# Stick-breaking attention weights as a product of two exponentials, with the scores captured by ScalarE and masked by GpSimd

### What is the reference?

```python
z = jnp.einsum('bqhd,bkhd->bhqk', q, k).astype(jnp.float32) * (HEAD_DIM ** -0.5)
valid = k_pos[None, :] < q_pos[:, None]
log_keep = jnp.where(valid, jax.nn.log_sigmoid(-z), 0.0)
after = lax.cumsum(log_keep, axis=3, reverse=True) - log_keep
w = jnp.where(valid, jnp.exp(jax.nn.log_sigmoid(z) + after), 0.0)
return jnp.einsum('bhqk,bkhd->bqhd', w.astype(v.dtype), v)
```

### Which lines change?

The capture from PSUM becomes an exp on ScalarE, e = exp(z). GpSimd caps e and sets what lies above the diagonal to zero, in place. ScalarE takes ln(1 + e), VectorE scans, ScalarE takes exp(-sum), and VectorE multiplies the two. The order of the loops of ScalarE and VectorE changes, and the making of the additive masks goes away. The room of the old mask stays allocated.

```diff
@@ gpsimd of attend, new
+            for u in range(NU):
+                if u:
+                    pool.wait_ge(masked, 2 * u)
+                pool.wait_ge(z_taken, u + 1)
+                if u < NP:
+                    t = z[u % 3][:, 0:WP]
+                    pool.tensor_scalar(t, t, EXP_CAP, None, ALU.min).then_inc(masked, 1)
+                    pool.wait_ge(masked, 2 * u + 1)
+                    for v in (t[:, 0:1024].rearrange("p (s x) -> p s x", s=2)[:, :, 384:512],
+                              t[:, 1280:1536].rearrange("p (s x) -> p s x", s=2),
+                              t[:, 1792:2048].rearrange("p (s x) -> p s x", s=2),
+                              t[:, 2048:2560].rearrange("p (s x) -> p s x", s=2)[:, :, 128:256]):
+                        mm = pool.affine_select(out=v, in_=v, compare_op=ALU.is_gt, fill=0.0, base=0,
+                                                pattern=[[0, 2], [-1, P]], channel_multiplier=1)
+                    mm.then_inc(masked, 1)
+                else:
...
+                    pool.tensor_tensor(new, new, spread(seen16[:, :], 1, NB), ALU.mult).then_inc(masked, 1)
@@ scalar of attend
+            def grow(u):
+                act.wait_ge(z_made, u + 1)
+                if u >= 3:
+                    act.wait_ge(t_made, turn_of(u - 3) + NG)
+                if u < NP:
+                    act.activation(z[u % 3][:, 0:WP], zP[:, :], ACT.Exp, scale=SC).then_inc(z_taken, 1)
...
             def softplus(u):
-                act.wait_ge(z_taken, u + 1 if u < NP else NP + 2 * (u - NP + 1))
+                act.wait_ge(masked, 2 * u + 2)
                 if u >= 2:
-                    act.wait_ge(arg_done, u - 1)
-                t = a[u % 2][:, 0:width(u)]
-                act.activation(t, z[u % 3][:, 0:width(u)], ACT.Exp).then_inc(grown, 1)
-                act.wait_ge(grown, u + 1)
-                act.activation(t, t, ACT.Ln, bias=1.0).then_inc(soft, 1)
+                    act.wait_ge(w_done, u - 1)
+                act.activation(a[u % 2][:, 0:width(u)], z[u % 3][:, 0:width(u)], ACT.Ln, bias=1.0).then_inc(soft, 1)
 
             act.preload_act_table_set("natural_log_exp_and_others")
+            grow(0)
+            grow(1)
             softplus(0)
-            softplus(1)
             for u in range(NU):
-                act.wait_ge(arg_done, u + 1)
-                act.activation(z[u % 3][:, 0:width(u)], z[u % 3][:, 0:width(u)], ACT.Exp).then_inc(w_done, 1)
+                act.wait_ge(summed, u + 1)
+                act.activation(a[u % 2][:, 0:width(u)], a[u % 2][:, 0:width(u)], ACT.Exp, scale=-1.0).then_inc(shrunk, 1)
+                if u + 1 < NU:
+                    softplus(u + 1)
+                if u + 2 < NU:
+                    grow(u + 2)
                 for n in range(NG):
...
-                if u + 2 < NU:
-                    softplus(u + 2)
@@ vector of attend
-            def take(u):
...
             def sums(u):
...
                 dve.tensor_tensor_scan(s[:, ::-1], k[:, 0:n][:, ::-1], s[:, ::-1], 0.0, ALU.mult, ALU.add).then_inc(summed, 1)
-                dve.wait_ge(summed, u + 1)
-                dve.tensor_tensor(z[u % 3][:, 0:n], z[u % 3][:, 0:n], s, ALU.subtract).then_inc(arg_done, 1)
+
+            def weights(u):
+                n = WP if u < NP else WS
+                dve.wait_ge(shrunk, u + 1)
+                dve.tensor_tensor(z[u % 3][:, 0:n], z[u % 3][:, 0:n], a[u % 2][:, 0:n], ALU.mult).then_inc(w_done, 1)
...
-            take(0)
+            sums(0)
             for u in range(NU):
-                if u + 1 < NU:
-                    take(u + 1)
-                sums(u)
+                weights(u)
                 if u:
                     take_out(u - 1)
+                if u + 1 < NU:
+                    sums(u + 1)
             take_out(NU - 1)
```

More of the change, by code:

```diff
@@ L64, in spread @@
     return ap.unsqueeze(axis).broadcast_to(shape)
-CAP = 40.0
+EXP_CAP = 2.0 ** 57
 ATT_AT = {(0, 3): 0, (1, 3): 512, (0, 2): 1024, (0, 0): 1408, (1, 2): 1536, (1, 0): 1920, (0, 1): 2048, (1, 1): 2304}
@@ L660, in scan @@
     st_in, st_out, masked = sem("ssm_in"), sem("ssm_out_sem"), sem("scan_masked")
-    bm_ready, hide_made = sem("bm_ready"), sem("att_hide_made")
+    bm_ready, keep_made = sem("bm_ready"), sem("att_keep_made")
     s_made, s_taken, aged = sem("S_made"), sem("S_taken"), sem("sst_aged")
@@ L714, in _ @@
             pool.memset(ba[:, :], 0.0).then_inc(ba_zero, 1)
[L715 to L719, removed]
+            pool.memset(m.att_keep[:, :], 1.0).then_inc(keep_made, 1)
+            pool.memset(m.att_keep_s[:, :], 1.0).then_inc(keep_made, 1)
+            pool.wait_ge(keep_made, 2)
             for g, t in ATT_AT:
                 e = ATT_AT[g, t] + (t + 1) * P
-                pool.tensor_scalar(m.att_hide[:, e - P:e], m.att_corner[:, :], CAP, None, ALU.add)
                 pool.memset(m.att_keep[:, e - 1:e], 0.0)
-            pool.memset(m.att_keep_s[:, PAST + LSEQ - 1:ATT_S:PAST + LSEQ], 0.0).then_inc(hide_made, 1)
+            pool.memset(m.att_keep_s[:, PAST + LSEQ - 1:ATT_S:PAST + LSEQ], 0.0).then_inc(keep_made, 1)
         @block.tensor
@@ L967, in attend @@
     wT = sb("att_wT", [P, NG, 512])
-    hide, keep, keep_s = m.att_hide, m.att_keep, m.att_keep_s
-    seen16, hide16 = sb("att_seen16", [P, LSEQ]), sb("att_hide16", [P, LSEQ])
+    keep, keep_s = m.att_keep, m.att_keep_s
+    seen16 = sb("att_seen16", [P, LSEQ])
     by_head, half = sb("att_by_head", [P, H]), sb("att_half", [P, 2])
@@ L983, in attend @@
     zeroed, q_ready = sem("att_zeroed"), sem("past_q_ready")
-    z_made, z_taken, grown, soft, summed = sem("att_grown"), sem("att_z_made"), sem("att_z_taken"), sem("att_soft"), sem("att_summed")
-    shared_bank, arg_done, w_done = sem("att_shared_bank"), sem("att_arg"), sem("att_w")
+    z_made, z_taken, masked, soft, summed = sem("att_z_made"), sem("att_z_taken"), sem("att_masked"), sem("att_soft"), sem("att_summed")
+    shared_bank, shrunk, w_done = sem("att_shared_bank"), sem("att_shrunk"), sem("att_w")
     t_made, t_taken, o_made, o_taken = sem("att_t_made"), sem("att_t_taken"), sem("att_o_made"), sem("att_o_taken")
@@ L1040, in _ @@
                 pool.tensor_copy(qB[r, :, :, g, :], m.qkT[r, 0:4, SEQ:TOK].rearrange("p k (b q) -> p k b q", b=NSEQ)).then_inc(q_ready, 1)
+            pool.wait_ge(q_ready, 2)
+            for u in range(NU):
[14 more added lines that the diff above has]
+                else:
+                    t = z[u % 3][:, 0:WS]
+                    pool.tensor_scalar(t, t, EXP_CAP, None, ALU.min).then_inc(masked, 1)
+                    pool.wait_ge(masked, 2 * u + 1)
+                    pool.wait_ge(half_done, 1)
+                    new = t.rearrange("p (b k) -> p b k", b=NB)[:, :, PAST:]
+                    pool.tensor_tensor(new, new, spread(seen16[:, :], 1, NB), ALU.mult).then_inc(masked, 1)
         @block.tensor
@@ L1045, in scores @@
                 if u:
-                    pe.wait_ge(z_taken, u if u <= NP else NP + 2)
+                    pe.wait_ge(z_taken, u)
                 if u < NP:
@@ L1142, in _ @@
             width = lambda u: WP if u < NP else WS
+            def grow(u):
[4 more added lines that the diff above has]
+                    act.activation(z[u % 3][:, 0:WP], zP[:, :], ACT.Exp, scale=SC).then_inc(z_taken, 1)
+                else:
+                    to = z[u % 3][:, 0:WS].rearrange("p (b k) -> p b k", b=NB)
+                    act.activation(to[:, :, 0:PAST], zP[:, 0:NB * PAST].rearrange("p (b k) -> p b k", b=NB), ACT.Exp, scale=SC)
+                    act.activation(to[:, :, PAST:], zP[:, NB * PAST:NB * KS].rearrange("p (b k) -> p b k", b=NB), ACT.Exp,
+                                   scale=SC).then_inc(z_taken, 1)
             def softplus(u):
-                act.wait_ge(z_taken, u + 1 if u < NP else NP + 2 * (u - NP + 1))
+                act.wait_ge(masked, 2 * u + 2)
                 if u >= 2:
-                    act.wait_ge(arg_done, u - 1)
-                t = a[u % 2][:, 0:width(u)]
-                act.activation(t, z[u % 3][:, 0:width(u)], ACT.Exp).then_inc(grown, 1)
-                act.wait_ge(grown, u + 1)
-                act.activation(t, t, ACT.Ln, bias=1.0).then_inc(soft, 1)
+                    act.wait_ge(w_done, u - 1)
+                act.activation(a[u % 2][:, 0:width(u)], z[u % 3][:, 0:width(u)], ACT.Ln, bias=1.0).then_inc(soft, 1)
             act.preload_act_table_set("natural_log_exp_and_others")
+            grow(0)
+            grow(1)
             softplus(0)
-            softplus(1)
             for u in range(NU):
-                act.wait_ge(arg_done, u + 1)
-                act.activation(z[u % 3][:, 0:width(u)], z[u % 3][:, 0:width(u)], ACT.Exp).then_inc(w_done, 1)
+                act.wait_ge(summed, u + 1)
[4 more added lines that the diff above has]
+                    grow(u + 2)
                 for n in range(NG):
@@ L1181, in _ @@
             dve.wait_ge(half_done, 2)
```

(9 more changed lines are left out.)

### What does the profiler show before the change?

How to read it: one execution, slowest core, us unless ns; L and a number is a source line. 1 busy time by engine, 2 the same in 40 slices (tenths; PEclk the granted TensorE clock), 3 DMA queues, 4 the chain that set the end, 5 groups by cost and what they waited for, 6 DMA issues and landing times.

```text
span 2013.4 us, 28767 instructions
## 1 busy us (share of the span) xinstructions
PE 1886.8 (94%) x10525; PEld 1609.9 (80%) x10525; DVE 1366.4 (68%) x2564; ACT 715.3 (36%) x959; POOL 784.0 (39%) x539
## 2 busy tenths in 40 slices
PE   5999876687999999999999999989999999999998
PEld 4999544476988888888888878878888888888887
DVE  4244568465287889579687957467777777777774
ACT  3013206542133453455355435523323323323322
POOL 2000300011045775676677577544332333333331
PEclk8999987898999999999999999999999999999999
DMA  8336734551235796799699689999999999999981
GB/s 326 95 99 29 274 100 169 182 178 53 63 120 172 237 379 228 274 378 341 203 350 391 233 281 357 336 360 379 358 326 323 316 328 315 326 325 326 316 288 52
DMA packets 222865, 512.78 MB, mean 255 GB/s; under 512 B 34792, under 2 KB 131304, under 8 KB 217648
## 3 DMA queue, kind: packets, MB, share of 16 engines
q1 hardware_dynamic: 174096, 312.22, 46.9%
q0 software_dynamic: 46080, 167.79, 22.7%
q10 hardware_dynamic: 2592, 31.51, 3.9%
HBM read 438.78 MB, written 72.38 MB: 254 GB/s over the span
## 4 chain that ended last, share of the span: by engine, by line
PE 61%; DMA 4%; POOL 3%; SPq 1%; DVE 1%; ACT 1%; issue 1%; DVEq 0%; ACTq 0%; POOLq 0%
PE experts_ps L1913 31%; PE experts_ps L1895 26%; DMA u_raw<-in_uT 2%; PE experts_ps L1906 2%; POOL u_low L183 2%; DMA s_ar<-scratch_HG 1%; PE experts_ps L1883 1%; ACT u_high L2002 1%; SPq L1811 0%; POOL gather_rows L1749 0%; PE experts_ps L1931 0%; POOL s_vr L1749 0%; ACT token_gates L2074 0%; DMA s_vr<-in_v_tab 0%; SPq L1863 0%
## 5 line engine op out<-in xcount | busy, mean ns | idle before, releaser
L1895 PE MATMUL experts_ps<-h2h,u_high 128*128 128x480 f32 x1024 | 396.1, 387 | 7.2 <-POOL u_low L183 7.2
L183 POOL TENSOR_TENSOR u_low<-u_raw,u_high 128x1024 fp32r<-128x1024 f32 x128 | 311.1, 2431 | 221.6 <-ACT u_high L2002 178.2
L1913 PE MATMUL experts_ps<-s_ah,s_vh 128*128 128x480 f32 x1024 | 388.5, 379 | 8.2 <-DVE s_al L2274 8.2
L1895 PE MATMUL experts_ps<-h2l,u_high 128*128 128x480 f32 x1024 | 388.1, 379 | 0.0
L1895 PE MATMUL experts_ps<-h2h,u_low 128*128 128x480 f32 x1024 | 388.0, 379 | 0.0
L1913 PE MATMUL experts_ps<-s_al,s_vh 128*128 128x480 f32 x1024 | 387.7, 379 | 0.0
L1913 PE MATMUL experts_ps<-s_ah,s_vl 128*128 128x480 f32 x1024 | 387.7, 379 | 0.0
L1737 POOL DMA_INDIRECT gather_rows<-in_v_tab,expert_index x128 | 189.1, 1477 | 332.7 <-DVE u_raw L2286 229.5
L2026 ACT CAST s_vh<-s_vr 128x1024 fp32r<-128x1024 f32 x128 | 134.5, 1051 | 423.6 <-PE experts_ps L1913 401.1
L2272 DVE TENSOR_TENSOR s_vl<-s_vr,s_vh 128x1024 fp32r<-128x1024 f32 x128 | 156.7, 1224 | 145.2 <-ACT s_vh L2026 145.2
L1895 PEld LDWEIGHTS experts_ps<-h2h,u_high 128*128 128x128 f32 x1024 | 193.0, 189 | 39.4 <-POOL u_low L183 11.1
(11 more groups left out here) (413 smaller groups left out, 2838.7 us busy)
## 6 DMA issues: line engine op xcount, KB each, us to landing
u_raw<-in_uT SPq DMA_DIRECT2D x128, 512.0 KB, 4.4
s_vr<-in_v_tab SPq DMA_DIRECT2D x128, 512.0 KB, 6.5
scratch_HG<-s_ar SPq DMA_DIRECT2D x128, 240.0 KB
scratch_G<-token_gates ACTq DMA_DIRECT2D x15, 2048.0 KB, 10.5
s_ar<-scratch_HG SPq DMA_DIRECT2D x128, 240.0 KB, 5.4
token_gates<-scratch_G SPq DMA_DIRECT2D x30, 960.0 KB, 10.2
mod_first<-in_w_ada SPq DMA_DIRECT2D x4, 2048.0 KB, 10.1
wa_second<-in_w_ada SPq DMA_DIRECT2D x4, 2048.0 KB, 8.3
```

Source lines behind the costliest of these rows:

```text
L183: eng.tensor_tensor(self.low[:, s, :, :], self.raw[:, s, :, :], self.high[:, s, :, :].bitcast(F32), ALU.subtract).then_inc(self.low_done, 1)
L1895: mm = pe.matmul(hP[:, slot, 0:NDENSE], w[:, slot, k, :], x[:, k, 0:NDENSE], start=(k == 0 and w is u.high and x is m.h2h), stop=(k == KD ...
L1913: mm = pe.matmul(yP[:, c, 0:NDENSE], v[:, s, c * P:(c + 1) * P], a[:, s, 0:NDENSE], start=(start and a is ah and v is vh), stop=(stop and ...
```

### How long did it take before?

| what | value |
|---|---|
| time, median of 3 runs | 2021.18 us (2018.58 to 2021.39) |
| the profiled execution | 2015.48 us, span 2013.4 us |
| PE (TensorE matmul) busy | 1886.8 us, 94% |
| DVE (VectorE) busy | 1366.4 us, 68% |
| POOL (GpSimd) busy | 784.0 us, 39% |
| ACT (ScalarE) busy | 715.3 us, 36% |
| share of PE in the chain that ended last | 61% |

### Faster or slower?

Run time went up by 1.0%.

| what | before | after |
|---|---|---|
| time, median of 4 runs | 2021.01 us | 2037.89 us (2035.74 to 2041.13) |
| ratio to before, 95% interval | 1 | 1.0101 [1.0075, 1.0127] |
| the profiled execution | 2015.48 us, span 2013.4 us | 2041.13 us, span 2039.3 us |
| PE / DVE / ACT / POOL busy | 1886.8 / 1366.4 / 715.3 / 784.0 us | 1895.5 / 1358.4 / 713.6 / 841.0 us |

The account below looks back on a forecast made before the run. The attention stage counts, with ScalarE tying VectorE or pacing it at 11 to 12 us a unit. Last weights about 3 us later, plus 2 us per slow group; no full sum given; 2024.5 us, 8 in 10 between 2019 and 2031.

Parts of the forecast that it names:

- the length of the cap: On GpSimd in the attention stage: the cap estimated at 3 to 5 us, from 0.30 us for 128 columns.
- GpSimd's slack: In the attention stage: four selects of 0.42 us and a 3 to 5 us cap fit into a cycle of 11 us.
- a ring, but one through TensorE: In the attention stage: outputs, next scores, capture and copies form a ring, so TensorE decides how much worse it gets.
- The new order of the loops: VectorE loses its 2.82 us capture but waits for ScalarE's exponential before multiplying; gain at most 0.5 us a unit.
- The predicted cycle: VectorE per prompt unit: 5.48 + 2.32 + 2.83 + about 0.7 = 11.3 us, against 11.8 before.
- 1.5 was predicted: Start of the attention stage: some 1.5 us lost, as the second unit's capture stands ahead of the first logarithm.
- the 3 us of loss from this order: Attention stage, all six units followed: the last weights come about 3 us later than before.
- TensorE's clock: An outputs group took 4.42 us at the slow clock, 2.38 at the fast; a longer slow stretch adds 2 us per group.

### Why was the prediction wrong?

**The main cause.** GpSimd's cap, one 128x2560 pass per prompt unit and 128x2112 per sample unit, costs all of the 17 us (2021.01 to 2037.89 us). With the cap alone left out, selects and masks kept, the kernel took 0.9998 of the time before [0.9983, 1.0013], and the attention stage 102.3 us in place of 119.6. The forecast was 2024.5 us in a range of 2019 to 2031; the measured time is above it.

**The step that failed first: the length of the cap.** The prediction put it at 3 to 5 us, from 0.30 us for 128 columns. It takes 6.65 to 6.69 us undisturbed. Plain proportion from that very row gives 0.30 / 128 x 2560 = 6.0 us, and no row was given for going below it. The size matters: at 3 to 5 us the cap would just have fitted into the ring of the next step (4.6 + 5 + 1.5 = 11.1 us at most).

**The second: GpSimd's slack, taken to be a whole cycle of 11 us.** The prediction did see a ring, but one through TensorE; the one that set the pace runs through GpSimd, whose work doesn't run beside a whole cycle. ScalarE captures the next scores only after the logarithm of this unit, and the next logarithm waits for the cap and the selects of what was captured: 2.34 + 2.29 us on ScalarE, and all of GpSimd's time, close a ring. In an 11.3 us cycle 6.7 us are left for GpSimd, and it needs 6.7 + 1.5 = 8.2 us even undisturbed. With six fills that read nothing in place of the cap, 7.3 us long, the scans and multiplications kept their lengths, yet the kernel took 1.0042 [1.0020, 1.0064] of the time before and the attention stage 7.7 us more than without the cap. At least the 2.6 us of it that fall before the first scan are this wait alone; later the selects were held off too (3.04 and 3.95 us in place of 1.49).

**The third, not in the prediction at all: GpSimd and VectorE hold each other off.** In the kernel after a scan took 8.81 us and multiplications 5.77 and 4.62 us, where 5.48 and 2.82 us are their own lengths, and caps that began during a scan took 9.62 and 10.13 us in place of 6.7. With the cap moved off the chain, onto data that nobody waits for, the scans of the second to the fourth unit still took 7.67 to 8.27 us and multiplications up to 4.51 us, the kernel took 1.0022 [1.0008, 1.0037] of the time before, and the stage 5.4 us more than without the cap. The Trainium skill, "SBUF — State Buffer", section "Who interferes with whom", states the rule: a VectorE instruction with two SBUF inputs contends with a GpSimd instruction that reads SBUF, not with one that only writes it, and the later one blocks. The runs agree on both halves, 8.27 us for a scan beside a cap and 5.49 us beside fills, and nearly on the blocking: a cap begun during a scan ended 6.45 us after it, where it takes 6.65 us by itself.

**Both together.** In the kernel after one cycle is 2.34 + 2.29 + 9.62 + 3.07 = 17.3 us, and logarithms start 17.5 us apart, where scans of the kernel before start 11.0, 14.7 and 11.2 us apart. The stage grew from 101.4 to 119.6 us. Of the 17.4 us that the cap adds to it, fills in the chain give 7.7 and a cap beside it 5.4; the remaining 4.3 us would fit a cap that is held off while everything waits for it. How much is wait and how much hold-off is not settled: the first of the two holds some hold-off, and the remainder is 2.1 us if all three are taken against the kernel with no GpSimd work per unit, as the kernel without the cap had one 2 us slower group of outputs. Both parts are shown; their sizes are not.

**What held.** The new order of the loops gains next to nothing although VectorE loses a 2.82 us pass: the exponential now stands between scan and multiplication, and VectorE idles 2.40 us for it. The predicted cycle was 11.3 us; with no GpSimd work per unit, scans started 11.23 us apart. In that kernel the first scan started 1.2 us later in the stage than before (15.06 against 13.83 us after its beginning; 1.5 was predicted).

**A further miss: the 3 us of loss from this order.** The kernel with no GpSimd work per unit took 0.9994 [0.9975, 1.0014] of the time before, and its stage was 1.4 us shorter. Its last weights did come later, 83.4 us after the stage's beginning against 81.6. But in the kernel before TensorE turned the last weights only 3.1 us after they were ready, having outputs of the unit before to finish, and in the other 0.5 us after: the delay fell into that gap. The other also had its first group of outputs 2 us faster (2.38 us at a granted clock of 1.00, against 4.42 us at 0.52).

**TensorE's clock did not decide how much worse it got, as the prediction had it.** In the kernel before three groups of prompt scores took 3.95 to 4.11 us at a granted clock of about 0.6, and one of outputs 4.42 us at 0.52, near the lower level of 1.2 GHz; in the kernel after it was again three groups of scores (4.04 to 4.12 us, about 0.6) and one of outputs (4.29 us at 0.54), and later groups of the prompt took 2.37 to 2.44 us at 1.00 in both. Ahead of the outputs stands the turning of the first weights, at 0.50 in both; before it TensorE had been idle for 6.7 us in the kernel before and for 14.2 us in the kernel after. Over the stage TensorE's busy time grew from 68.9 to 71.7 us, so slower matmuls can hold 2.8 of the 18.2 us at most.

### What carries over to other kernels?

Before work is moved to GpSimd, scale its length from the nearest row of the same kind in proportion, and ask which ring it closes: slack is the cycle less all that stands in series with it, not the cycle. Then list what VectorE runs at the same time; here two-input scans and multiplications against a GpSimd pass that reads cost both engines time, even with no data between them. An engine freed of a pass gives little back if another engine's step is now in series with it.

### What did the runs show of the hardware?

- A cap (tensor_scalar, min) on GpSimd over 128x2560 f32 took 6.65 us, 2.6 ns a column, where VectorE's two-input multiplication of that size took 2.83 us. Fills on GpSimd were quicker: six of 1280 f32 columns in 7.28 us, 0.95 ns a column.
- The hold-off is nearly exclusive. The cap at 349.87 us beside a scan that ends at 353.04 us ended 6.45 us after the scan, nearly its own length. The other way about, the multiplications caught behind a cap (at 338.04 and 356.68 us) ended 1.81 us after it, 1.0 us less than their own 2.83 us. The profile's page calls spans on GpSimd rough.
- The profile books the time of being held off as busy time: GpSimd's cap and VectorE's multiplication show as long, not as waiting.
